# ScalarE takes half of the first row scalings in two stages, and two squares move from the dilated stage into the next one

## The chip, the cores and the metric

The kernel runs on one core of one Trainium2 chip. The core has five engines that run side by side: TensorE (PE, matrix products and transposes), VectorE (DVE), ScalarE (ACT), GpSimd (POOL) and SyncE (SP), which issues the transfers here. Each engine works through its own list of instructions strictly in the order in which they stand, and waits at a semaphore until another engine has counted it up. The metric is the time of one execution on the device in microseconds (us); lower is better.

## The reference, cut to what matters

Two groups of 512 tokens of width 1024 go through two layers with the same weights. Each layer normalizes its input rows, mixes tokens, and adds the result to the rows:

```
def rms_norm(x, g):
    xf = x.astype(jnp.float32)
    y = xf * lax.rsqrt(jnp.mean(xf * xf, axis=-1, keepdims=True) + RMS_EPS)
    return (y * g.astype(jnp.float32)).astype(x.dtype)

for i in range(DEPTH):                       # DEPTH = 2
    h = rms_norm(x, norm_g[i])
    y = dilated_mixer(h, ...) if i % N_MIXERS == 0 else mla_mixer(h, ...)
    x = x + y
return rms_norm(x, final_norm_g)
```

Layer 0 is the dilated-window attention with 8 heads and 3 dilations, layer 1 the latent attention, whose input projection gives 384 query latents, 256 key/value latents, 32 rotary columns and a gate of 1024. The change is about the two norms at the front of the two layers: for each row the sum of squares, the reciprocal root, and the scaling of the row.

## The kernel before, in words

The activations stay in `X`, 8 tiles of 128 rows by 1024 columns (`NT` = 8): tiles 0 to 3 are the first group (b = 0), tiles 4 to 7 the second (b = 1). All products are in float32 split into a high and a low part (`HI`, `LO`), three products for each.

The program has three blocks that matter here, with all engines meeting between one and the next: `stage_a` (dilated attention), `stage_b_in` (second norm, latents and gates) and `stage_b_heads` (the heads of the latent attention).

Each norm goes through these steps. ScalarE squares a row tile and sums it along the row (`square`, `last_square`: ACTIVATE with an accumulator, L324 and L472). VectorE's `rate` makes the mean of it (L489, L1156), GpSimd the power -0.5 (L293, L1053). VectorE's `scale(b, c)` multiplies the row tiles of group b by it, columns 0 to 511 for c = 0 and 512 to 1023 for c = 1, into `scaled_x`: four instructions of 128x512 for each call (L498, L1165). TensorE transposes them, four 128x128 blocks for each of 8 column blocks k (L749, L1281). ScalarE takes the high part out of each transposed block with the gain (`norm_turn`, hTh L330, hTbh L1081), VectorE the low part (hTl L505, hTbl L1175), and the projections may then use block k. In `stage_a`, `x_scaled` counts the calls of `scale`; in `stage_b_in` a semaphore of that name does the same.

In `stage_a` GpSimd also makes the low part of the first weight block (wl, L296), right behind the first power. After the eighth head a written list, `LAST_TURNS`, sets the order of the last output rows, the squares of the rows and the first mean of the second norm. Its squares of tiles 0 to 3 feed the mean and power of group 0 still in this block; the squares of tiles 4 to 7 end the list, each behind the last two output halves of its tile (L662 is VectorE's add of such a half to `X`).

In `stage_b_in` SyncE first issues the transfer of the weights of the query latents (1.5 MB, L1021) and then four small ones: three columns of gains (L1023) and the rotary table (L1024). ScalarE and VectorE wait for the four small ones (`small_loaded`) before their first `norm_turn`. ScalarE then alternates for k = 0 to 7 between `norm_turn(0, k)` and `split_w(0, k)`, the high part of the weights of block k (wbh, L1074). VectorE's list is `rate(1)`, `scale(0, 0)`, `scale(0, 1)`, the eight `norm_turn(0, k)`, `scale(1, 0)`, `scale(1, 1)`. GpSimd's list is what the change does not touch, and it stands in this order:

```
            pool.wait_ge(mean_ready, 1)
            pool.tensor_tensor(rstd[:, cols], ms[:, cols], minus_half[:, cols], ALU.pow).then_inc(rstd_ready, 1)
            pool.memset(key_rope, 0.0).then_inc(zeroed, 1)
            pool.wait_ge(zeroed, 1)
            for k in range(KT):
                cols = slice(k * CQ, (k + 1) * CQ)
                pool.wait_ge(w_hi, k + 1)
                pool.tensor_tensor(w[LO][:, cols], raw[:, cols], w[HI][:, cols], ALU.subtract).then_inc(w_split, 1)
```

The eight subtractions are the low parts of the same weights (wbl, L1059). `mean_ready` is counted by `rate(1)`.

TensorE transposes the eight column blocks of group 0 (`norm_turns(0, 0)`, `norm_turns(0, 1)`; from the fifth block on each waits until VectorE has taken the block four before it), and then makes the latents row tile by row tile (`latent_rows(0, i)`, L1298): for each k it waits for `turn_taken` and for `w_split` k + 1, and multiplies three times 128x384. The result of a row tile is squared by ScalarE (L1090).

Of the kernel before, what the change touches and what calls it, by code (L numbers as in the profile page):

```python
# [13 lines left out]
ACT = mybir.ActivationFunctionType  # L14
# [3 lines left out]
D = 1024  # L18
KT = D // P
S = 512  # L20
NB = 2
QT = S // P
NT = NB * QT
HALF = D // 2
# [78 lines left out]
              ("row", 2), ("row", 3), ("weigh", 1, 2), ("row", 4), ("row", 5), ("weigh", 1, 3), ("gated", 1),  # L103
              ("square", 0), ("row", 6), ("row", 7), ("square", 1), ("square", 2), ("square", 3), ("rate", 0)]
for i_last in range(NT // 2, NT):
    LAST_TURNS += [("row", 2 * i_last), ("row", 2 * i_last + 1), ("square", i_last)]


def row_no(h, r):
# [47 lines left out]
def stage_a(nc, io, X, after, ident, minus_half, x_loaded):  # L157


    with ExitStack() as ctx:  # L160
# [3 lines left out]
        def sem(name):  # L164
            return ctx.enter_context(nc.semaphore(name))
# [17 lines left out]
        ss = sb("ss", [P, NT])  # L183
# [19 lines left out]
        squared = sem("squared")  # L203
        mean_ready = sem("mean_ready")
        rstd_ready = sem("rstd_ready")
        x_scaled = sem("x_scaled")
        raw_loaded = [sem(f"raw_loaded{i}") for i in range(2)]
        bias_loaded = sem("bias_loaded")
        w_hi = sem("w_hi")
# [107 lines left out]
        def _(act):  # L317
# [3 lines left out]
            def square(i):  # L321

                act.wait_ge(x_loaded[i], 16)
                act.activation(junk[i], X[:, i, :], ACT.Square, accum_out=ss[:, i:i + 1]).then_inc(squared, 1)  # L324
# [8 lines left out]
            def split_weights(h, name):  # L333

                k, slot = PROJ.index(name), block_slot(name)
                act.wait_ge(raw_loaded[slot], h * 80 + 16 * (k // 2 + 1))

                if not (is_first(h) and k < 2):
                    act.wait_ge(proj_done[1], proj_no(h, name) - 1)
                act.activation(w[HI][:, slot, :], raw[:, slot, :], ACT.Copy).then_inc(w_hi, 1)  # L340
# [58 lines left out]
            for i in range(QT):  # L399
                square(i)  # L400
            split_weights(0, "q0")
            square(QT)
            square(QT + 1)
            act.wait_ge(g_loaded, 16)
# [79 lines left out]
        def _(dve):  # L484
# [6 lines left out]
            def scale(b, c):  # L491

                cols = slice(c * HALF, (c + 1) * HALF)
                if b:
                    dve.wait_ge(turned, (c + 1) * KT // 2)
                for j in range(QT):
                    i = b * QT + j
                    ins = dve.tensor_scalar(scaled_x[:, j, cols], X[:, i, cols], rstd[:, i:i + 1], None, ALU.mult)  # L498
                ins.then_inc(x_scaled, 1)
# [240 lines left out]
        def _(pe):  # L740
            def norm_turns(b, ks):
                for k in ks:
                    n = b * KT + k
                    if k % (KT // 2) == 0:
                        pe.wait_ge(x_scaled, 2 * b + k // (KT // 2) + 1)
                    if n >= 4:
                        pe.wait_ge(turn_taken, n - 3)
                    for j in range(QT):
                        ins = pe.transpose(norm_ps[n % 4][:, j * P:(j + 1) * P],  # L749
                                           scaled_x[:, j, k * P:(k + 1) * P], ident[:, :])  # L750
                    ins.then_inc(turned, 1)
# [178 lines left out]
def stage_b_in(nc, io, X, after, ident, minus_half, keep):  # L930

    cT, kT, gateT = keep["cT"], keep["kT"], keep["gateT"]
    with ExitStack() as ctx:
# [3 lines left out]
        def sem(name):  # L937
            return ctx.enter_context(nc.semaphore(name))
# [26 lines left out]
        raw_loaded = sem("b_raw_loaded")  # L965
        mean_ready = sem("b_mean_ready")
        rstd_ready = sem("b_rstd_ready")
        x_scaled = sem("b_x_scaled")
        turned = sem("b_turned")
        turn_hi = sem("b_turn_hi")  # L970
        turn_taken = sem("b_turn_taken")
# [97 lines left out]
        @block.scalar  # L1069
        def _(act):  # L1070
            def split_w(c, k):
                act.wait_ge(raw_loaded, 16 * (c + 1))
                cols = slice(k * widths[c], (k + 1) * widths[c])
                act.activation(w[HI][:, cols], raw[:, cols], ACT.Copy).then_inc(w_hi, 1)  # L1074

            def turn(n, dst, scale=None):
                act.wait_ge(turned, n + 1)
                if scale is None:
                    act.activation(dst, turn_ps[n % 4][:, :], ACT.Copy).then_inc(turn_hi, 1)
                else:  # L1080
                    act.activation(dst, turn_ps[n % 4][:, :], ACT.Copy, scale=scale).then_inc(turn_hi, 1)  # L1081

            def norm_turn(b, k):
                turn(b * KT + k, hT[HI][:, k, b * S:(b + 1) * S], g_col[:, k:k + 1])

            def square(c, i):
                n = c * NT + i
                act.wait_ge(lat_done, n + 1)
                cols = (CQ, CKV)[c]
                act.activation(latent(c, i), proj_ps[n % 4][:, 0:cols], ACT.Square,  # L1090
                               accum_out=stat[:, 0, c, i:i + 1]).then_inc(lat_squared, 1)

            def latent_turn(c, b, k):
                turn((TQ, TKV)[c] + b * ktiles[c] + k, cT[c][HI][:, k, b * S:(b + 1) * S],
                     (gq_col, gkv_col)[c][:, k:k + 1])

            def split_gate(g):
                act.wait_ge(graw_loaded[GATES[g]], 16)
                if g < 2:
                    act.wait_ge(lat_done, (g + 1) * NT)  # L1100
                else:
                    act.wait_ge(gate_done, 2 * (g - 1))
                act.activation(gw_all(HI, g), gateT[:, GATES[g], :], ACT.Copy).then_inc(g_hi, 1)

            act.wait_ge(small_loaded, 64)
            for k in range(KT):
                norm_turn(0, k)
                split_w(0, k)
            square(0, 0)
            square(0, 1)  # L1110
            for k in range(4):
                norm_turn(1, k)
            square(0, 2)
            for k in range(4, KT):
                norm_turn(1, k)
            for i in range(3, NT - 1):
                square(0, i)
            act.wait_ge(lat_done, NT)
            for k in range(KT):
                split_w(1, k)  # L1120
            square(0, NT - 1)
            for k in range(KQ):
                latent_turn(0, 0, k)
            for i in range(NT):
                square(1, i)
                if i == 2:
                    split_gate(0)
            split_gate(1)
            for c in range(2):
                for b in range(NB):  # L1130
                    for k in range(ktiles[c]):
                        if c or b:
                            latent_turn(c, b, k)
            for b in range(NB):
                n = TR + b
                act.wait_ge(turned, n + 1)
                for par in range(2):
                    ins = act.activation(kT[HI][B_NOPE:B_QK, par, b, :], turn_ps[n % 4][B_NOPE:B_QK, :], ACT.Copy)
                ins.then_inc(turn_hi, 1)
            for n in range(KT):  # L1140
                for b in range(NB):
                    act.wait_ge(gate_done, 2 * n + b + 1)
                    act.activation(gateT[:, GATES[n], b * S:(b + 1) * S], proj_ps[(2 * n + b) % 4][:, :], ACT.Exp,
                                   scale=-1.0).then_inc(gate_exp, 1)
                if n + 2 < KT:
                    split_gate(n + 2)
                if n == 2:
                    act.wait_ge(next_loaded, 32)
                    act.activation(w[HI][:, first_q], keep["raw_q"][:, :], ACT.Copy).then_inc(first_hi, 1)
                    act.activation(w[HI][:, first_kv], keep["raw_kv"][:, :], ACT.Copy).then_inc(first_hi, 1)  # L1150

        @block.vector
        def _(dve):
            def rate(b):
                cols = slice(b * QT, (b + 1) * QT)
                dve.tensor_scalar(ms[:, cols], ss[:, cols], 1.0 / D, RMS_EPS, ALU.mult, ALU.add).then_inc(mean_ready, 1)  # L1156

            def scale(b, c):

                cols = slice(c * HALF, (c + 1) * HALF)  # L1160
                if b:
                    dve.wait_ge(turned, (c + 1) * KT // 2)
                for j in range(QT):
                    i = b * QT + j
                    ins = dve.tensor_scalar(scaled_x[:, j, cols], X[:, i, cols], rstd[:, i:i + 1], None, ALU.mult)  # L1165
                ins.then_inc(x_scaled, 1)
# [11 lines left out]
            def norm_turn(b, k):  # L1178
                cols = slice(b * S, (b + 1) * S)
                turn(b * KT + k, hT[HI][:, k, cols], hT[LO][:, k, cols], g_col[:, k:k + 1])  # L1180
# [18 lines left out]
                dve.wait_ge(g_hi, g + 1)  # L1199
                dve.tensor_tensor(gw_all(LO, g), gateT[:, GATES[g], :], gw_all(HI, g), ALU.subtract).then_inc(g_split, 1)  # L1200

            rate(1)
            scale(0, 0)
            scale(0, 1)
            dve.wait_ge(small_loaded, 64)
            for k in range(KT):
                norm_turn(0, k)
            dve.wait_ge(rstd_ready, 1)
            scale(1, 0)
            scale(1, 1)  # L1210
# [65 lines left out]
        def _(pe):  # L1276
# [6 lines left out]

            def norm_turns(b, c):
                pe.wait_ge(x_scaled, 2 * b + c + 1)
                for k in range(c * KT // 2, (c + 1) * KT // 2):
                    turn(b * KT + k, [scaled_x[:, j, k * P:(k + 1) * P] for j in range(QT)])

# [812 lines left out]
```

## Time and profile before

| | |
|---|---|
| median of 3 runs | 1795.48 us (1794.8 to 1795.95) |
| the profiled execution | 1794.99 us |
| its span, first to last instruction | 1793.2 us |
| PE busy | 1726.0 us (96%) |
| DVE busy | 1103.4 us (62%) |
| ACT busy | 723.8 us (40%) |
| POOL busy | 410.7 us (23%) |
| mean granted TensorE clock | 0.991 of full speed |

Stage A runs from the start to about 1177 us, the block with the second norm from there, the heads of the latent attention behind it. An engine's busy share is an average over these. What an edit is worth is read from the stretch that it touches: at 11 to 20 us and at 1175 to 1200 us the other engines work and TensorE waits in places. In a row of the trace the idle time of an engine just ahead of an instruction stands in brackets, with the instruction or the transfer that ended it.

### The profile page before, as it was taken

What the parts mean: (1) busy time and instruction counts of PE and PEld (TensorE: products, weight loads), DVE (VectorE), ACT (ScalarE), POOL (GpSimd) and SP (SyncE); (2) the same over time, 40 slices, a digit from 0 to 9 for tenths busy, and PEclk for the clock granted to TensorE, in tenths of its full rate; (3) what the DMA queues carried; (4) which work ended last, traced back from release to release, by engine and by line L of the source; (5) the groups of instructions that cost most, each with busy time, mean ns of one, the idle gap of its engine ahead of it and who ended that gap; (6) DMA issues with size and microseconds to landing.
All of it is one profiled execution on the core that took longest, in us unless ns stands there. A gap on an engine that the chain in (4) does not pass through costs nothing. (4 is left out here: it accounts for less than half of the span.)

```text
span 1793.2 us, 24677 instructions
## 1 busy us (share of the span) xinstructions
PE 1726.0 (96%) x8720; PEld 1454.9 (81%) x8720; DVE 1103.4 (62%) x1973; ACT 723.8 (40%) x1465; POOL 410.7 (23%) x325
## 2 busy tenths in 40 slices
PE   6999999999999999999999999979998999999996
PEld 5888888888888888888888888769786788888884
DVE  5444555455445446356355454663897898989988
ACT  5232322322312312322232232252315877777775
POOL 1002002002002001000200200121004877777772
PEclk9999999999999999999999999999999999999998
DMA  4111011112012111111111101020100000000002
GB/s 164 43 64 48 29 39 63 36 36 71 23 35 70 35 35 58 35 35 58 47 35 58 48 24 36 1 83 31 59 0 27 27 27 26 26 26 20 6 13 112
DMA packets 23241, 76.75 MB, mean 43 GB/s; under 512 B 3088, under 2 KB 3216, under 8 KB 22928
## 3 DMA queue, kind: packets, MB, share of 16 engines
q1 hardware_dynamic: 23184, 75.98, 12.5%
q8 instruction: 37, 0.61, 0.1%
q14 instruction: 20, 0.16, 0.0%
HBM read 71.77 MB, written 4.19 MB: 42 GB/s over the span
## 5 line engine op out<-in xcount | busy, mean ns | idle before, releaser
L766 PE MATMUL bankA<-hTh,wh 128*128 128x512 f32 x1280 | 505.8, 395 | 0.4 <-DVE hTl L505 0.4
L766 PE MATMUL bankA<-hTh,wl 128*128 128x512 f32 x1280 | 498.8, 390 | 0.0
L766 PE MATMUL bankA<-hTl,wh 128*128 128x512 f32 x1280 | 498.6, 390 | 0.0
L304 POOL TENSOR_TENSOR prob<-prob,wt_blk 128x1024 f32<-128x1024 f32 x16 | 42.9, 2684 | 1047.5 <-DVE wt_blk L650 1047.5
L766 PEld LDWEIGHTS bankA<-hTh,wl 128*128 128x128 f32 x1280 | 240.2, 188 | 51.0
L766 PEld LDWEIGHTS bankA<-hTh,wh 128*128 128x128 f32 x1280 | 240.6, 188 | 50.4 <-issue 3.5
L766 PEld LDWEIGHTS bankA<-hTl,wh 128*128 128x128 f32 x1280 | 240.7, 188 | 46.5
L555 DVE TENSOR_TENSOR qk<-bankA,qk 128x512 fp32r<-128x512 f32 x96 | 66.4, 691 | 337.4 <-ACT qk L370 337.4
L370 ACT ACTIVATE qk<-bankA 128x512 fp32r<-128x512 f32 x96 | 57.2, 596 | 421.3 <-PE bankA L766 356.5
L531 DVE TENSOR_TENSOR wl<-raw,wh 128x1024 fp32r<-128x1024 f32 x78 | 98.8, 1267 | 32.4 <-ACT wh L340 29.9
L1607 POOL TENSOR_TENSOR probb<-probb,inv 128x512 f32<-128x512 f32 x96 | 100.0, 1042 | 46.5 <-DVE inv L1789 40.5
L662 DVE TENSOR_TENSOR X<-bankA,X 128x512 f32<-128x512 f32 x128 | 83.9, 685 | 41.2 <-PE bankA L865 41.2
L389 ACT ACTIVATE prob<-prob,negmax 128x256 f32<-128x256 f32 x128 | 63.5, 497 | 93.5 <-DVE negmax L622 93.5
L538 DVE TENSOR_TENSOR pTl<-bankA,pTh 128x512 fp32r<-128x512 f32 x64 | 42.8, 688 | 88.8 <-ACT pTh L354 88.8
L1793 DVE TENSOR_TENSOR pTbl<-bankB,pTbh 128x512 fp32r<-128x512 f32 x128 | 86.9, 685 | 14.7 <-ACT pTbh L1707 13.1
L1696 ACT ACTIVATE probb<-bankB,negmaxb 128x512 f32<-128x512 f32 x128 | 87.5, 688 | 9.6 <-DVE negmaxb L1782 8.4
L1707 ACT ACTIVATE pTbh<-bankB 128x512 fp32r<-128x512 f32 x128 | 75.4, 596 | 30.7 <-PE bankB L1906 30.0
L1782 DVE TENSOR_REDUCE negmaxb<-bankB 128x1 f32<-128x512 f32 x128 | 86.3, 680 | 1.3 <-PE bankB L1895 1.0
L1821 DVE TENSOR_TENSOR X<-bankB,X 128x512 f32<-128x512 f32 x128 | 84.4, 680 | 2.8 <-PE bankB L1942 2.7
L340 ACT ACTIVATE wh<-raw 128x1024 fp32r<-128x1024 f32 x80 | 84.3, 1054 | 0.1
L1906 PEld LDWEIGHTS bankB<-ident,probb 128*128 128x128 f32 x512 | 63.0, 140 | 17.3 <-issue 1.9
L1906 PE MATMUL bankB<-ident,probb 128*128 128x128 f32 x512 | 75.1, 272 | 1.1 <-ACT probb L1703 0.9
(228 smaller groups left out, 3457.6 us busy)
## 6 DMA issues: line engine op xcount, KB each, us to landing
raw<-a_w_in SPq DMA_DIRECT2D x80, 512.0 KB, 3.3
bias<-alibi SPq DMA_DIRECT2D x8, 512.0 KB, 4.5
raw_out<-a_w_out SPq DMA_DIRECT2D x8, 512.0 KB, 5.3
gateT<-b_w_gate SPq DMA_DIRECT2D x8, 512.0 KB, 4.1
raw_o<-b_w_out SPq DMA_DIRECT2D x16, 256.0 KB, 2.6
raw_q<-b_w_q SPq DMA_DIRECT2D x8, 384.0 KB, 3.9
X<-x_prompt SPq DMA_DIRECT2D x4, 512.0 KB, 5.3
X<-x_sample SPq DMA_DIRECT2D x4, 512.0 KB, 8.6
```

Of the source, the lines that this page charges most:

```text
L340: act.activation(w[HI][:, slot, :], raw[:, slot, :], ACT.Copy).then_inc(w_hi, 1)
L531: dve.tensor_tensor(w[LO][:, slot, :], raw[:, slot, :], w[HI][:, slot, :], ALU.subtract).then_inc(w_split, 1)
L555: dve.tensor_tensor(lo, ps, hi, ALU.subtract).then_inc(proj_taken[b], 1)
L662: dve.tensor_tensor(X[:, n, cols], banks[r % len(banks)][:, :], X[:, n, cols], ALU.add).then_inc(row_taken, 1)
L766: ins = pe.matmul(proj_ps[b][:, :], w[a][:, slot, k * P:(k + 1) * P], hT[c][:, k, b * S:(b + 1) * S], start=(i == 0), stop=(i == last))
L1607: pool.tensor_tensor(tile, tile, inv[:, u, t:t + 1].to_broadcast([P, S]), ALU.mult).then_inc(prob_ready, 1)
L1696: act.activation(prob[:, u % 2, t, :], ps[:, :], ACT.Exp, bias=negmax[:, u, t:t + 1], accum_out=total[:, u, t:t + 1]).then_inc(ring_taken[ ...
L1707: act.activation(pT[HI][:, kb % 2, :], turn_ps[turning(p, s)[1]][:, :], ACT.Copy).then_inc(turn_hi, 1)
L1782: dve.tensor_reduce(negmax[:, u, t:t + 1], ps[:, :], AX.X, ALU.max, negate=True).then_inc(negmax_ready, 1)
L1793: dve.tensor_tensor(pT[LO][:, kb % 2, :], turn_ps[turning(p, s)[1]][:, :], pT[HI][:, kb % 2, :], ALU.subtract).then_inc(turn_taken, 1)
L1821: dve.tensor_tensor(X[:, i, cols], ps[:, :], X[:, i, cols], ALU.add).then_inc(ring_taken[slot], 1)
L1906: ins = pe.transpose(turn_ps[bank][:, t * P:(t + 1) * P], prob[:, u % 2, t, kb * P:(kb + 1) * P], ident[:, :])
```

## The change

Three edits, in the words of the code:

- In `stage_a`, ScalarE scales columns 0 to 511 of row tiles 2 and 3, behind its split of the first weight block, and VectorE's `scale(0, 0)` shrinks to tiles 0 and 1. `scale(0, 1)` stays with VectorE whole. TensorE's first transposes wait for `x_scaled_too` as well.
- In `stage_b_in`, ScalarE scales row tiles 2 and 3 of group 0 in both column halves at the head of its list, and VectorE's `scale(0, 0)` and `scale(0, 1)` shrink to tiles 0 and 1.
- The squares of tiles 6 and 7 leave `LAST_TURNS`. ScalarE makes them in `stage_b_in`, behind `split_w(0, 2)` and `split_w(0, 3)`. `rate(1)` needs them and moves on VectorE from the head of its list to behind `norm_turn(0, 5)`. GpSimd's list stays as it is.

```diff
 for i_last in range(NT // 2, NT):
-    LAST_TURNS += [("row", 2 * i_last), ("row", 2 * i_last + 1), ("square", i_last)]
+    LAST_TURNS += [("row", 2 * i_last), ("row", 2 * i_last + 1)]
+    if i_last < NT - 2:
+        LAST_TURNS += [("square", i_last)]
...
             split_weights(0, "q0")
+            act.wait_ge(rstd_ready, 1)
+            for j in range(QT // 2, QT):
+                ins = act.activation(scaled_x[:, j, 0:HALF], X[:, j, 0:HALF], ACT.Copy, scale=rstd[:, j:j + 1])
+            ins.then_inc(x_scaled_too, 1)
             square(QT)
...
-                for j in range(QT):
+                for j in range(QT // 2 if (b, c) == (0, 0) else QT):
...
+                    if b == 0 and k == 0:
+                        pe.wait_ge(x_scaled_too, 1)
...
+            for c in range(2):
+                cols = slice(c * HALF, (c + 1) * HALF)
+                for j in range(QT // 2, QT):
+                    ins = act.activation(scaled_x[:, j, cols], X[:, j, cols], ACT.Copy, scale=rstd[:, j:j + 1])
+                ins.then_inc(x_scaled_too, 1)
             act.wait_ge(small_loaded, 64)
             for k in range(KT):
                 norm_turn(0, k)
                 split_w(0, k)
+                if k in (2, 3):
+                    i = NT - 4 + k
+                    if k == 3:
+                        act.wait_ge(x_squared, 1)
+                    act.activation(early[:, 0:D], X[:, i, :], ACT.Square,
+                                   accum_out=ss[:, i:i + 1]).then_inc(x_squared, 1)
...
-                for j in range(QT):
+                for j in range(QT if b else QT // 2):
...
-            rate(1)
             scale(0, 0)
             scale(0, 1)
             dve.wait_ge(small_loaded, 64)
             for k in range(KT):
                 norm_turn(0, k)
+                if k == KT - 3:
+                    dve.wait_ge(x_squared, 2)
+                    rate(1)
...
                 pe.wait_ge(x_scaled, 2 * b + c + 1)
+                if b == 0:
+                    pe.wait_ge(x_scaled_too, c + 1)
```

## Rows read from the trace of the kernel before

**Rows 1.** Windows by stage: busy us (instructions) by engine, clock, DMA share, GB/s.
```profile
core 0: us, PE busy (x) PEld busy (x) DVE busy (x) ACT busy (x) POOL busy (x), PEclk, DMA share, GB/s
200.00:600.00 400.00, 396.66 (x1963) 334.27 (x1962) 204.53 (x383) 108.33 (x217) 28.61 (x12) 1.00 0.14 45
1200.00:1230.00 30.00, 30.00 (x189) 29.85 (x188) 11.78 (x25) 9.63 (x26) 3.04 (x6) 1.00 0.12 41
```

**Rows 2.** Timeline of the start: start us, duration us, engine, line, operation, [idle before].
```profile
11.10 2.34 POOL L296 TENSOR_TENSOR wl<-raw,wh 128x1024 fp32r<-128x1024 f32 x1
11.16 2.56 DVE L498 TENSOR_SCALAR prob<-X,rstd 128x512 f32<-128x512 f32 x1 [1.15 <-POOL rstd L293]
13.64 0.47 DVE L498 TENSOR_SCALAR prob<-X,rstd 128x512 f32<-128x512 f32 x1
14.44 0.47 DVE L498 TENSOR_SCALAR prob<-X,rstd 128x512 f32<-128x512 f32 x1
12.55 1.06 ACT L324 ACTIVATE valh<-X 128x1024 fp32r<-128x1024 f32 x1
16.18 1.48 ACT L330 ACTIVATE hTh<-bankA,g_col 128x512 fp32r<-128x512 f32 x2 [2.48 <-PE bankA L749]
14.96 3.68 PE L749 MATMUL bankA<-ident,prob 128*128 128x128 f32 x16 [14.96 <-DVE prob L498]
```

**Rows 3.** Timeline where stage A ends and the next block begins.
```profile
1175.48 0.68 DVE L662 TENSOR_TENSOR X<-bankA,X 128x512 f32<-128x512 f32 x1
1176.19 1.06 ACT L472 ACTIVATE prob<-X 128x1024 f32<-128x1024 f32 x1
1177.16 0.19 ACT L472 ACTIVATION_READ_ACCUMULATOR prob<-X 128x1 f32 x1
1177.60 0.34 SPq L1021 DMA_DIRECT2D gateT<-b_w_cq  x1
1184.70 0.69 ACT L1081 ACTIVATE hTbh<-bankB,gb_col 128x512 fp32r<-128x512 f32 x1 [7.35 <-DMA rope_tab<-rope_tok]
```

**Rows 4.** Timeline of ScalarE and VectorE in the second norm, and two squares back to back.
```profile
1166.92 1.04 ACT L472 ACTIVATE prob<-X 128x1024 f32<-128x1024 f32 x1
1167.96 1.04 ACT L472 ACTIVATE prob<-X 128x1024 f32<-128x1024 f32 x1
1192.17 0.56 ACT L1074 ACTIVATE wbh<-gateT 128x384 fp32r<-128x384 f32 x1
1190.37 0.75 DVE L1175 SCALAR_TENSOR_TENSOR hTbl<-bankB,gb_col,hTbh 128x512 fp32r<-128x512 f32 x1 [0.24 <-ACT hTbh L1081]
```

**Rows 5.** Timeline of GpSimd in the second norm, and the product that waits for it.
```profile
1177.89 1.17 POOL L1053 TENSOR_TENSOR row_rstd<-row_ms,minus_half 128x4 f32<-128x4 f32 x1 [5.43 <-DVE row_ms L1156]
1179.02 1.26 POOL L1054 MEMSET gateT<- 128x1024 f32 x1
1185.94 7.88 POOL L1059 TENSOR_TENSOR wbl<-gateT,wbh 128x384 fp32r<-128x384 f32 x8 [5.66 <-ACT wbh L1074]
1193.97 0.41 PE L1298 MATMUL bankB<-wbh,hTbh 128*128 128x384 f32 x1 [0.22 <-POOL wbl L1059]
```

**Rows 6.** Timeline: VectorE and GpSimd in each other's way, at three places.
```profile
1179.31 1.26 DVE L1165 TENSOR_SCALAR gateT<-X,row_rstd 128x512 f32<-128x512 f32 x1
1193.02 1.08 DVE L1165 TENSOR_SCALAR gateT<-X,row_rstd 128x512 f32<-128x512 f32 x1
1141.42 1.90 POOL L304 TENSOR_TENSOR prob<-prob,wt_blk 128x1024 f32<-128x1024 f32 x1
1142.53 1.86 DVE L656 TENSOR_TENSOR w_outl<-raw_out,w_outh 128x1024 fp32r<-128x1024 f32 x1 [4.90 <-ACT w_outh L347]
1143.27 2.88 POOL L304 TENSOR_TENSOR prob<-prob,wt 128x1024 f32<-128x1024 f32 x1
```

**Rows 7.** Windows: the granted clock around two gaps of TensorE; columns as in rows 1.
```profile
1142.00:1145.00 3.00, 0.26 (x3) 0.02 (x1) 2.47 (x3) 1.47 (x3) 3.00 (x2) 1.00 0.00 0
1147.00:1149.00 2.00, 1.44 (x7) 1.36 (x7) 1.28 (x2) 0.60 (x1) 0.00 (x0) 0.50 0.00 0
1149.00:1151.00 2.00, 2.00 (x11) 2.00 (x10) 0.19 (x1) 0.60 (x1) 0.00 (x0) 0.50 0.00 0
1151.00:1153.00 2.00, 2.00 (x16) 2.00 (x16) 0.72 (x2) 0.60 (x1) 0.00 (x0) 0.80 0.00 0
```

**Rows 8.** Timeline: ScalarE's squares that follow latent rows, and a later wait of TensorE.
```profile
1194.77 0.49 ACT L1090 ACTIVATE early<-bankB 128x384 f32<-128x384 f32 x1 [2.03 <-PE bankB L1298]
1198.93 0.49 ACT L1090 ACTIVATE early<-bankB 128x384 f32<-128x384 f32 x1 [3.58 <-PE bankB L1298]
1283.96 0.50 PE L1319 MATMUL bankB<-hTbh,wbh 128*128 128x512 f32 x1 [2.36 <-DVE wbl L1200]
```

More of the change, by code:

```diff
@@ L205, in stage_a @@
         rstd_ready = sem("rstd_ready")
-        x_scaled = sem("x_scaled")
+        x_scaled, x_scaled_too = sem("x_scaled"), sem("x_scaled_too")
         raw_loaded = [sem(f"raw_loaded{i}") for i in range(2)]
@@ L967, in stage_b_in @@
         rstd_ready = sem("b_rstd_ready")
-        x_scaled = sem("b_x_scaled")
+        x_scaled, x_scaled_too, x_squared = sem("b_x_scaled"), sem("b_x_scaled_too"), sem("b_x_squared")
         turned = sem("b_turned")
```

## The prediction

> **What bounds the kernel now.** I read the windows by stage first. TensorE is busy for 396.66 of 400 us in the middle of stage A, and for all 30.00 us of the stretch behind the second norm's first group [rows 1]. In such stretches TensorE alone sets the time, so whatever starts it earlier or later ahead of them is passed on one to one. The edits touch two places ahead of such stretches: the start, where TensorE has nothing to do until 14.96 us [rows 2], and the border to the second norm, 1175 to 1195 us. For both I read the timelines engine by engine and asked, at each product, which wait ended last. At the start it is VectorE's scalings. At the border three things lie in series: the end of stage A, set by ScalarE's last square [rows 3]; the landing of the small transfers issued behind it, for which ScalarE waits 7.35 us [rows 3]; and then a belt of ScalarE, VectorE and GpSimd working block by block, whose last link, GpSimd's low part of weight block 7, releases the product at 1193.97 [rows 5]. Scaling the first rows is not in that series: it is done long before the transfers land at 1184.70.
>
> The sum is made against the profiled execution, 1794.99 us (span 1793.2 and 1.8 outside it). It lies 0.5 below the median shown, 1795.48.
>
> **Edit 1, the start.** VectorE's first scaling begins at 11.16 and takes 2.56 us instead of 0.47, because GpSimd's subtraction (11.10 to 13.44) is in its way; the others follow 0.40 apart, the fourth ends at 14.91, and TensorE starts at 14.96 [rows 2]. With two instead of four, the second ends at 13.64 + 0.47 = 14.11, and TensorE starts at 14.16: 2 x 0.40 = 0.8 us earlier. ScalarE's two scalings are not in the trace in this form. A 128x1024 square takes 1.06 [rows 2], and the 128x384 weight copy 0.56 [rows 4], so one of 128x512 lies between 0.5 and 1.06; I take 0.6, nearest to the row of 384 columns. They begin with the power, at about 11.15, and end by 12.4 (13.3 at the upper bound), ahead of VectorE's 14.11 in both cases. Behind them on ScalarE stand two squares, which move from 13.7 to about 14.9. The next user, the first high part, then has its block at 16.18 - 0.8 = 15.4 [rows 2], so this slack of 0.5 us hides them; at the upper bound they would give back 0.4 of the gain. The transposes run at the 1.2 GHz level (16 of them 0.21 us apart), and if the rise to 2.4 GHz came no earlier than before, the 0.8 us brought forward would be worth half. So the edit is worth 0.4 to 0.8; I take 0.8. The stretch behind is TensorE's [rows 1], so it arrives at the border whole.
>
> **Edit 3a, the end of stage A.** VectorE's last add ends at 1176.16, the last square runs from 1176.19 to 1177.35, and SyncE's first issue follows at 1177.60 [rows 3]. Without squares 6 and 7, the add is last, and the next block begins 1177.35 - 1176.16 = 1.2 us earlier. The transfers are issued earlier by the same, and their landing moves from 1184.70 to 1183.5. This gain would be given in full, did nothing behind it change.
>
> **Edit 2, scaling at the border.** It takes four VectorE scalings of about 0.4 off, and puts four of 0.6 on ScalarE, 2.4 us inside the 7.35 us for which it waits for transfers [rows 3]. Worth nothing: TensorE is done with the first four blocks earlier, and then waits longer. The cover leaves 7.35 - 2.4 = 4.9 us, so nothing comes of it even at 1.06 each.
>
> **Edit 3b, two squares in ScalarE's belt.** Two squares back to back are 1.04 apart [rows 4], so every high part from block 4 on comes 2 x 1.04 = 2.1 us later in the belt, and 2.1 - 1.2 = 0.9 later by the clock. Weight block 7 is ready on ScalarE at 1192.73 + 0.9 = 1193.6. By itself this costs 0.9. The new waits on ScalarE and VectorE are met when they are reached: square 7 ends near 1189.7, VectorE asks for it at 1192.0.
>
> **Edit 3c, the mean that GpSimd waits for.** This is the step that decides. `rate(1)` moves behind `norm_turn(0, 5)`, but GpSimd's list begins with the wait for it. Queued behind that wait are the power (1.13 to the next start), the clearing of the rotary tile, and all eight low parts of the weights, 7.88 us [rows 5]; and TensorE's latent rows cannot begin block 0 without the first of them. In before, the mean was there at 1177.8 and the eight ran from 1185.94, step by step with ScalarE. Now:
> - VectorE's low part of block 5 ended at 1190.37 + 0.75 = 1191.12 [rows 4]; with the 0.9 from above it ends at 1192.0. The mean takes 0.17: 1192.2.
> - The power: 1.1, to 1193.3. The clearing took 1.26 [rows 5], of which some 0.37 was a wait for the VectorE scaling in flight until 1179.39, so 0.9 alone (1.26 at most): 1194.25.
> - The eight low parts alone are 7.9 us, with 1202.1 as their end. But VectorE now comes to its eight scalings of group 1 at 1194.0, right at their start. Where both meet, the rows show them taking turns: a scaling started at 1179.31 was held to the end of the clearing (1.26 instead of 0.47), another at 1193.02 until GpSimd's last low part ended (1.08); and at 1142.53 VectorE's subtraction got in at the end of one GpSimd product although the next was ready, which then took 2.88 instead of 1.90 [rows 6]. Taking turns, each of the eight low parts waits for one scaling of 0.40: 8 x 0.40 = 3.2. The last ends at 1205.3, against 1193.82 in before. That is 11.5 us later, with the 1.2 and the 0.9 in it.
>
> The Trainium skill, "SBUF — State Buffer", section Who interferes with whom, says that a VectorE instruction in a two-port mode and GpSimd hold one shared pair of ports for a whole instruction each, by order of issue, and that the other blocks. These rows agree (2.56, 1.26 and 1.08 us for 0.47). Whether by that rule VectorE's eight go first or in turn, the sum is the same 11.5; only a GpSimd that kept the ports would end at 1202.1.
>
> **TensorE's clock.** Between its last transpose (about 1190) and the first low part (1195.6) TensorE stands for more than 5 us, and then gets one block of three products each 1.4 us. After a gap of 2.88 us in 1142 to 1145 the granted clock was 0.50, and it was still 0.50 in windows in which TensorE was busy 1.44 and 2.00 of 2 us; it rose in the window from 1151 [rows 7]. So I expect the 1.2 GHz level through the eight blocks (three products there are about 1.0, less than GpSimd's 1.4, so free of cost) and for some microseconds into the next row tile, which takes 1198.93 - 1194.77 = 4.16 us at full clock [rows 8]. The last block costs 0.5 more, and I take 2 us more at half speed, of which half is lost: 0.5 + 1.0 = 1.5. Bounds: 0 (clock already up), and 0.5 + 3.7 = 4.2 (7.4 us at half speed).
>
> **Sum.** -0.8 (start) + 11.5 (border) + 1.5 (clock) = +12.2: 1794.99 + 12.2 = 1807.2 us, 0.7% slower. VectorE's scaling of group 1 is late too (about 1199.5 for its first half), but TensorE needs it only after two row tiles, at about 1210. The transfer of the key/value weights is issued behind the eighth low part, at about 1205.4 instead of 1193.85; it is used at 1227 in before and some 11 later now, so that stays hidden. TensorE's next wait of note is for VectorE at 1283.96, 2.36 us [rows 8]; VectorE's chain ahead of it starts from TensorE's own transposes and shifts with them, so it takes up nothing.
>
> **Rivals.**
> - *GpSimd keeps the ports* once it has them, and the scalings wait until 1202.1: +8.3 at the border, so -0.8 + 8.3 + 1.5 = +9.0, 1804.0 us. For it: VectorE was held in all four meetings shown. Against: GpSimd's 2.88 for 1.90 at 1143.27, where VectorE got in between two of its products.
> - *The clock stays low for long*: the upper bound of 4.2 in place of 1.5, 1809.9 us. For it: rows 7 at a busy share of 72%. Against: none of the stretches behind is short of work for TensorE.
> - *The queue behind the mean doesn't matter, no change*: GpSimd's low parts run ahead of the wait. Then ScalarE's belt binds: block 7 at 1193.6, its low part at 1194.65 against 1193.82, +0.8, and -0.8 from the start: 1795.0. Against: the order of GpSimd's list, and nothing in the trace shows an engine passing a wait.
> - *The other side, faster*: the same, and TensorE does not need the low parts at the belt's pace, so the 1.2 us from the end of stage A are kept: 1794.99 - 0.8 - 1.2 = 1793.0. It decides at 1193.97: this holds only if TensorE's wait for low part 7 there (0.22 us [rows 5]) has 0.9 us of slack behind it, which a full 30.00 us of 30 denies.
>
> **How the numbers follow.** Forecast 0.72 (its own range 1805.5 to 1809.0); ports kept 0.14; clock low for long 0.08; no change 0.03; faster 0.02; a rest of 0.01 beyond. About 0.2%, 3.6 us, is what can be told from no change. The range takes in ports kept and the clock's upper bound, with 1.5 us below the first for a clock that costs nothing: 1802.5 to 1810.0. Faster by over 0.2% needs 1791.9 or less, which no case gives, so it keeps 0.01; within 0.2% has the no-change and the faster case and a little for a hold that is made up later, 0.05; slower 0.94.
>
> **What would show it.** Right: TensorE's first transpose at 14.2 and the last add of stage A followed by SyncE's issue within 0.4 us; GpSimd idle at the border until about 1191.4 (all border times 0.8 earlier than above, for the start), its eight low parts taking about 11 us with VectorE's scalings at 1.4 each instead of 0.40; the first latent row's square near 1205.5 instead of 1194.77; TensorE at clock 0.5 there. Wrong: low parts that start at about 1184, or a border that ends within 2 us of before.

## The result, and the profile after

The changed kernel takes 1803.13 us (median of 6 runs, 1802.79 to 1804.03), the kernel before 1795.68 beside it (6 runs): ratio 1.0043, 95% interval [1.003, 1.0056], 7.5 us slower. The direction and the place were as forecast. The size was put at 12.2, and 1803.13 lies outside the forecast's own range of 1805.5 to 1809.0; it is nearest to the 1804.0 of the rival "GpSimd keeps the ports", whose mechanism the trace denies (below).

The head of the page of the changed kernel: the same work (before: PE 1726.0 us), in a span 8.0 us longer.

```profile
span 1801.2 us, 24677 instructions
PE 1727.4 (96%) x8720; PEld 1454.7 (81%) x8720; DVE 1105.3 (61%) x1967; ACT 727.0 (40%) x1471; POOL 411.0 (23%) x325
```

Timeline of TensorE at the start of the changed kernel; the line numbers have moved (L774 is the product, L757 the transpose).

```profile
14.20 3.68 PE L757 MATMUL bankA<-ident,prob 128*128 128x128 f32 x16 [14.20 <-DVE prob L504]
17.52 0.78 PE L774 MATMUL bankA<-hTh,wh 128*128 128x512 f32 x1
18.10 0.63 PE L774 MATMUL bankA<-hTl,wh 128*128 128x512 f32 x1
18.52 0.63 PE L774 MATMUL bankA<-hTh,wl 128*128 128x512 f32 x1
19.60 0.48 PE L774 MATMUL bankA<-hTh,wh 128*128 128x512 f32 x1
```

And the same stretch of the kernel before.

```profile
18.29 0.61 PE L766 MATMUL bankA<-hTh,wh 128*128 128x512 f32 x1
18.74 0.40 PE L766 MATMUL bankA<-hTl,wh 128*128 128x512 f32 x1
18.98 0.39 PE L766 MATMUL bankA<-hTh,wl 128*128 128x512 f32 x1
19.56 0.48 PE L766 MATMUL bankA<-hTh,wh 128*128 128x512 f32 x1
```

TensorE starts 0.76 us earlier than in [rows 2], and leads by 0.77 at its first product. But that product and the two behind it are 0.58 and 0.42 apart, at the 1.2 GHz level, where before they are 0.45 and 0.24: here the clock rose only after 19 us, before by 18.7. At the first product of block 1 the lead is gone: 19.60 against 19.56.

The border, engine by engine in order of time; the lines answer to [rows 3], [rows 5] and [rows 8]. L1175 is the mean, L1061 the power, L1062 the clearing, L1067 the low parts, L1184 VectorE's scaling, L1098 the square behind a finished latent row.

```profile
1176.59 0.34 SPq L1029 DMA_DIRECT2D gateT<-b_w_cq  x1
1183.54 0.69 ACT L1089 ACTIVATE hTbh<-bankB,gb_col 128x512 fp32r<-128x512 f32 x1 [4.35 <-DMA rope_tab<-rope_tok]
1191.94 0.16 DVE L1175 TENSOR_SCALAR row_ms<-row_ss 128x4 f32<-128x4 f32 x1
1192.18 1.01 POOL L1061 TENSOR_TENSOR row_rstd<-row_ms,minus_half 128x4 f32<-128x4 f32 x1 [19.55 <-DVE row_ms L1175]
1193.13 0.95 POOL L1062 MEMSET gateT<- 128x1024 f32 x1
1194.16 9.08 POOL L1067 TENSOR_TENSOR wbl<-gateT,wbh 128x384 fp32r<-128x384 f32 x8
1195.39 0.66 PE L1321 MATMUL bankB<-wbh,hTbh 128*128 128x384 f32 x1 [5.21 <-POOL wbl L1067]
1203.39 0.41 PE L1321 MATMUL bankB<-wbh,hTbh 128*128 128x384 f32 x1 [0.39 <-POOL wbl L1067]
1204.19 0.49 ACT L1098 ACTIVATE early<-bankB 128x384 f32<-128x384 f32 x1 [10.56 <-PE bankB L1321]
1208.38 0.49 ACT L1098 ACTIVATE early<-bankB 128x384 f32<-128x384 f32 x1 [3.61 <-PE bankB L1321]
```

GpSimd is idle for 19.55 us until the mean comes. All that stands behind that wait in its list starts there, and TensorE waits 5.21 us for the first low part. The eighth is done at 1203.24 instead of 1193.82. The first latent row's square is 9.4 us later than in [rows 8].

Behind the border the lag is 9.4 us up to the gate stage (the part of the block that makes the gates), and 7.9 to 8.1 from there to the end. What lies between is one wait of TensorE, in both kernels 2.4 us long. First the windows behind it in the kernel before (it ends at 1283.96 [rows 8]; the clock is the third number from the end), then the end of the wait in the changed kernel, then its windows.

```profile
1284.00:1286.00 2.00, 2.00 (x7) 1.57 (x8) 1.97 (x2) 0.00 (x0) 0.00 (x0) 0.73 0.00 0
1286.00:1288.00 2.00, 2.00 (x6) 1.55 (x5) 1.97 (x2) 0.00 (x0) 0.00 (x0) 0.50 0.00 0
```

```profile
1293.41 0.50 PE L1342 MATMUL bankB<-hTbh,wbh 128*128 128x512 f32 x1 [2.37 <-DVE wbl L1219]
```

```profile
1293.00:1295.00 2.00, 1.59 (x7) 1.31 (x8) 1.97 (x3) 0.00 (x0) 0.00 (x0) 1.00 0.00 0
1295.00:1297.00 2.00, 2.00 (x11) 1.62 (x10) 2.00 (x1) 0.00 (x0) 0.00 (x0) 1.00 0.00 0
```

Before ran some 3 us at half clock there, the changed kernel none: 1.6 us of the lag come back in these two executions. The change has no part in it that the runs show. Of the eleven kernels profiled without added work in this wait, the clock fell there in six (before, the mean late alone, the low parts first, the start alone, the transposes alone, and group 1 scaled by ScalarE) and stayed up in five.

### The profile page after: what moved, and what is told of

Read it like the earlier page. It is cut to its first block and busy times, and to the rows that moved or that the text cites. A ratio compares the mean times of both kernels' runs of the same rounds, so it can differ in the third digit from the quotient of the medians.

```text
span 1801.2 us, 24677 instructions
## 1 busy us (share of the span) xinstructions
PE 1727.4 (96%) x8720; PEld 1454.7 (81%) x8720; DVE 1105.3 (61%) x1967; ACT 727.0 (40%) x1471; POOL 411.0 (23%) x325
## 5 line engine op out<-in xcount | busy, mean ns | idle before, releaser
L774 PE MATMUL bankA<-hTh,wh 128*128 128x512 f32 x1280 | 506.0, 395 | 0.4 <-DVE hTl L511 0.4
L774 PE MATMUL bankA<-hTh,wl 128*128 128x512 f32 x1280 | 499.1, 390 | 0.0
L774 PE MATMUL bankA<-hTl,wh 128*128 128x512 f32 x1280 | 499.1, 390 | 0.0
L774 PEld LDWEIGHTS bankA<-hTh,wh 128*128 128x128 f32 x1280 | 240.6, 188 | 50.7 <-issue 3.5
L774 PEld LDWEIGHTS bankA<-hTh,wl 128*128 128x128 f32 x1280 | 240.5, 188 | 50.8
L774 PEld LDWEIGHTS bankA<-hTl,wh 128*128 128x128 f32 x1280 | 240.9, 188 | 46.3
```

The lines of the kernel that those rows point to most:

```text
L774: ins = pe.matmul(proj_ps[b][:, :], w[a][:, slot, k * P:(k + 1) * P], hT[c][:, k, b * S:(b + 1) * S], start=(i == 0), stop=(i == last))
```

## The experiments

Each was timed beside the kernel before on the same chip, and each ratio is to that. Medians of the kernel before differ by up to 0.8 us between the three sets (1794.76, 1795.17, 1795.59). So I read the terms of the border from the profiles, by one measure that leaves out what happened earlier: from ScalarE's first high part, when the transfers have landed, to its first square of a finished latent row.

| kernel | landed | first square | between | more than before |
|---|---|---|---|---|
| before | 1184.70 | 1194.77 | 10.07 | |
| second edit alone | 1185.95 | 1196.01 | 10.06 | 0.0 |
| squares ahead of the transfers | 1183.31 | 1193.60 | 10.29 | 0.2 |
| low parts first | 1183.04 | 1195.37 | 12.33 | 2.3 |
| mean late alone | 1185.05 | 1203.63 | 18.58 | 8.5 |
| changed, group 1 scaled by ScalarE | 1183.61 | 1202.92 | 19.31 | 9.2 |
| changed | 1183.54 | 1204.19 | 20.65 | 10.6 |

**The mean late, and nothing else.**

```diff
-            rate(1)
             scale(0, 0)
...
                 norm_turn(0, k)
+                if k == KT - 3:
+                    rate(1)
```

> The kernel before with one line moved: rate(1) stands behind norm_turn(0, 5) on VectorE, the squares and scalings stay where they were. Theory 'held queue': the mean is made at about 1191.2 instead of 1177.7, the power and the clearing end at about 1193.2, the eight low parts then run at 1.14 each against VectorE's scalings as in the changed kernel, the last ends near 1202.3 against 1193.82 in before: +8.5 at the border, 1803 to 1804.5 us in all. Rival 'the two squares in ScalarE's belt are the cost': they are not here, so the time is that of before, 1795.7 within 0.5.

Measured: 1804.28 us (4 runs, 1801.35 to 1805.1), ratio 1.0048 [1.0033, 1.0063]. One line moved makes the kernel as slow as the whole change. GpSimd's lines:

```profile
1191.62 1.01 POOL L1053 TENSOR_TENSOR row_rstd<-row_ms,minus_half 128x4 f32<-128x4 f32 x1 [18.79 <-DVE row_ms L1156]
1193.61 9.08 POOL L1059 TENSOR_TENSOR wbl<-gateT,wbh 128x384 fp32r<-128x384 f32 x8
```

The held queue is shown, at 8.5 us; in it are some 1.3 for taking turns with VectorE, measured further down. The changed kernel has 2.1 more by the table, which are the two squares, and 1.2 less for the earlier end of stage A, so it should be the slower one by 0.9. That its median is the lower one agrees with what lies behind the border in the two profiles: the changed kernel gets 1.6 back in the gate stage, the one with the mean late alone gets nothing there and loses another 1.6 near 1370 us, where its granted clock takes another course. These are single executions.

**The hold taken away.** GpSimd's list begins with the clearing and the eight low parts; the wait for the mean and the power stand behind them.

```diff
-            pool.wait_ge(mean_ready, 1)
-            pool.tensor_tensor(rstd[:, cols], ms[:, cols], minus_half[:, cols], ALU.pow).then_inc(rstd_ready, 1)
             pool.memset(key_rope, 0.0).then_inc(zeroed, 1)
...                                              # the eight low parts
+            pool.wait_ge(mean_ready, 1)
+            pool.tensor_tensor(rstd[:, cols], ms[:, cols], minus_half[:, cols], ALU.pow).then_inc(rstd_ready, 1)
```

> The changed kernel with GpSimd's list reordered in the second norm: clearing and the eight low parts first, then the wait for the mean and the power. Theory 'held queue': the hold is gone; what is left is ScalarE's belt, two squares (2.1 us) against 1.2 us from the end of stage A, so the last low part ends some 0.8 later than in before: 1795.5 to 1796.7 us. Rival 'squares are the cost': 1803 as in the changed kernel. Second question, group 1's scaling late (power at about 1195.7, first half scaled by 1197.5): TensorE needs it only at 1199.5, so no wait there; if this is wrong, a wait of up to 2 us ahead of the second group's transposes.

Measured: 1795.7 us (11 runs), ratio 1.0004 [0.9995, 1.0013].

```profile
1184.29 2.92 POOL L1064 TENSOR_TENSOR wbl<-gateT,wbh 128x384 fp32r<-128x384 f32 x3 [7.29 <-ACT wbh L1082]
1188.22 1.00 POOL L1064 TENSOR_TENSOR wbl<-gateT,wbh 128x384 fp32r<-128x384 f32 x1 [1.01 <-ACT wbh L1082]
1190.24 3.98 POOL L1064 TENSOR_TENSOR wbl<-gateT,wbh 128x384 fp32r<-128x384 f32 x4 [1.02 <-ACT wbh L1082]
1194.18 1.01 POOL L1067 TENSOR_TENSOR row_rstd<-row_ms,minus_half 128x4 f32<-128x4 f32 x1
```

The low parts follow ScalarE again, with two holes of 1.0 where ScalarE squares: 2.3 us by the table, where edit 3b was priced at 2.1, against 1.2 from the earlier end of stage A. Group 1's scaling, late by the power at 1194.18, held up nothing.

**The squares where ScalarE waits anyway.** They move ahead of `small_loaded`, and `rate(1)` right behind VectorE's first scalings.

```diff
+            for i in (NT - 2, NT - 1):
+                if i == NT - 1:
+                    act.wait_ge(x_squared, 1)
+                act.activation(early[:, 0:D], X[:, i, :], ACT.Square,
+                               accum_out=ss[:, i:i + 1]).then_inc(x_squared, 1)
             act.wait_ge(small_loaded, 64)
```

> The changed kernel with the two squares moved ahead of ScalarE's wait for the small transfers, and rate(1) right behind VectorE's first scalings. ScalarE idles there for 4.35 us in the changed kernel, the two squares take 2.1. Theory 'held queue, and the end of stage A is worth its 1.2 us': the mean is there at about 1181.5, the belt runs as in before but starts 1.0 to 1.2 us earlier: 1794.2 to 1795.0 us, a gain of 0.7 to 1.5. Rival 'the transfers land no earlier' (the gain of 1.2 is lost in landing time): 1795.7. Rival 'squares are the cost wherever they stand in this block': above 1797.

Measured: 1791.17 us (11 runs, 1790.58 to 1794.45), ratio 0.9982 [0.9973, 0.9991]: faster than both kernels.

```profile
1179.92 1.06 ACT L1121 ACTIVATE early<-X 128x1024 f32<-128x1024 f32 x1
1183.31 0.69 ACT L1089 ACTIVATE hTbh<-bankB,gb_col 128x512 fp32r<-128x512 f32 x1 [2.25 <-DMA rope_tab<-rope_tok]
1184.56 7.88 POOL L1067 TENSOR_TENSOR wbl<-gateT,wbh 128x384 fp32r<-128x384 f32 x8 [1.30 <-ACT wbh L1082]
```

After scalings and squares ScalarE still waits 2.25 us for the transfers, and the low parts take 7.88 as in [rows 5]. So the end of stage A is worth its 1.2 us once nothing behind it is held. The median gained 3.6, more than I expected. In the profile 1.1 to 1.4 of 2.8 is the border, and the rest is the clock in the gate stage, full in this execution. That the clock stayed up is luck as far as the runs show, and how much of the median it is, is not settled.

**What taking turns costs GpSimd.** ScalarE makes the eight scalings of group 1; VectorE has none.

```diff
+            act.wait_ge(rstd_ready, 1)
+            for c in range(2):
...
+                    ins = act.activation(scaled_x[:, j, cols], X[:, QT + j, cols], ACT.Copy,
+                                         scale=rstd[:, QT + j:QT + j + 1])
...
-            dve.wait_ge(rstd_ready, 1)
-            scale(1, 0)
-            scale(1, 1)
```

> The changed kernel, and ScalarE, idle for 10.6 us there, makes the eight scalings of group 1 in VectorE's place. It measures what taking turns at the shared place costs GpSimd. By the changed kernel's trace (a low part every 1.14 us, VectorE's scaling every 1.14): without VectorE a low part every 0.98, the eight end 8 x 0.16 = 1.3 us earlier, at about 1202.0 instead of 1203.24: 1801.5 to 1802.2 us. The prediction's size for it (each low part longer by a whole scaling, 0.40): 3.2 us earlier, 1800 us. If GpSimd were not slowed by VectorE at all: 1803.1.

Measured: 1802.87 us (4 runs), ratio 1.0045 [1.003, 1.006], above the 1801.5 to 1802.2 expected. The whole time can't be told from the changed kernel's: at the border its profile is 1.3 ahead, as expected, but its clock fell in the gate stage, and the changed kernel's did not. The rows at the border tell. First its low parts, then, of the changed kernel, one low part and two scalings.

```profile
1194.25 7.73 POOL L1067 TENSOR_TENSOR wbl<-gateT,wbh 128x384 fp32r<-128x384 f32 x8
```

```profile
1195.21 1.18 POOL L1067 TENSOR_TENSOR wbl<-gateT,wbh 128x384 fp32r<-128x384 f32 x1
1195.45 1.22 DVE L1184 TENSOR_SCALAR gateT<-X,row_rstd 128x512 f32<-128x512 f32 x1
1196.59 1.22 DVE L1184 TENSOR_SCALAR gateT<-X,row_rstd 128x512 f32<-128x512 f32 x1
```

Alone, eight low parts take 7.73; in turns with VectorE 9.08, 1.35 more, not 3.2. The engines do take turns, one each every 1.14 us. A low part comes every 0.97 alone, so a scaling of 0.40 between two of them costs 0.17. By this sum some 0.74 of each low part (1.14 - 0.40) keeps VectorE out, and the rest of it passes beside VectorE's work.

**The start, with and without a risen clock.** Three kernels: before with the first edit alone; before with TensorE's list headed by 70 transposes of the identity; and both.

```diff
+            for n in range(70):
+                pe.transpose(bank[7][:, 0:P], ident[:, :], ident[:, :])
```

> The kernel before with the first edit alone (ScalarE scales tiles 2 and 3 of the first column half at the start). TensorE's first transpose at 14.20 instead of 14.96. Theory 'the clock takes it back': TensorE runs at the 1.2 GHz level until about 19 us whenever it began, so by 20 us the lead is 0.1 or less and the time is 1795.7 within 0.4. The prediction: the lead of 0.8 stays, 1794.9.

> The kernel before with 70 transposes of the identity put at the head of TensorE's list, into a bank that nothing reads before its first use: work that only brings the clock up before 14.96. Theory 'the clock takes it back': the first 16 real transposes are 0.11 apart instead of 0.21, the first product starts at about 17.75 (bound by the high and low parts) instead of 18.29, and its blocks run at full clock: 0.4 to 1.0 us less, 1794.7 to 1795.3. Rival 'the clock does not matter at the start, the belt of high and low parts does': 1795.7.

> The same 70 transposes together with the first edit. Theory 'the clock takes it back': with the clock up already the edit's 0.76 is kept whole, so by 20 us this kernel leads the one with the transposes alone by 0.7 to 0.8, 1794.0 to 1794.5 us. Rival: the lead vanishes here too, behind the squares that ScalarE must make between the high parts: equal to the one with the transposes alone.

Measured: the edit alone 1794.41 us (11 runs), ratio 0.9997 [0.9988, 1.0006]; the transposes alone 1794.39 (11 runs), 0.9997 [0.9988, 1.0006]; both 1793.28 (11 runs), 0.9988 [0.9979, 0.9997]. Only both together are clear of no change. TensorE in the three, in this order:

```profile
14.29 3.29 PE L755 MATMUL bankA<-ident,prob 128*128 128x128 f32 x16 [14.29 <-DVE prob L502]
17.34 0.48 PE L772 MATMUL bankA<-hTh,wh 128*128 128x512 f32 x1
18.47 0.48 PE L772 MATMUL bankA<-hTh,wh 128*128 128x512 f32 x1
```

```profile
15.04 1.97 PE L749 MATMUL bankA<-ident,prob 128*128 128x128 f32 x16 [2.36 <-DVE prob L498]
18.62 0.48 PE L766 MATMUL bankA<-hTh,wh 128*128 128x512 f32 x1
```

```profile
14.24 1.97 PE L755 MATMUL bankA<-ident,prob 128*128 128x128 f32 x16 [1.01 <-DVE prob L502]
17.83 0.48 PE L772 MATMUL bankA<-hTh,wh 128*128 128x512 f32 x1
```

Block 1 begins at 19.56 in before, 19.60 in the changed kernel, 18.47 in the first of these with the very same edit. In that one the clock was up by 17.3 us. So the same edit came out as nothing in one execution and as 1.1 in another: my theory here, that the clock always takes it back, fell, and the prediction's 0.4 to 0.8 was too narrow for a single execution. With the clock up beforehand the edit is worth 18.62 - 17.83 = 0.79 at this place.

The other profiles say what it is worth on average. I read how far each has got at 23 us, by one high part of ScalarE, against the kernel before. Four kernels with the old start (before among them) lie at 0, 0.08, 0.34 and 1.01 us behind, mean 0.36; the six with the first edit and no transposes added at the start lie at 0.04, 0.02, -0.16, -0.39, -0.70 and -1.10 (minus is ahead), mean -0.38. The old start alone scatters by 1 us, and the means are 0.74 apart, close to the 0.8 of the prediction.

But such a lead does not arrive at the border whole. The kernel with both leads the one with the transposes alone by 0.88 us at 1142 us and by 0.13 at 1156, and SyncE's first issue comes at 1176.11 against 1176.23. In between the granted clock is down in both, and in the leading one it comes back later (0.65 against 0.93 in 1150:1152). That is one pair of executions.

**The second edit alone.** ScalarE scales tiles 2 and 3 of group 0 at the border (the diff is in the change above).

> The kernel before with the second edit alone (ScalarE scales tiles 2 and 3 of group 0 at the border). Both theories and the prediction: worth nothing, 1795.7 within 0.4, since ScalarE waits 7.35 us for the small transfers there and TensorE waits behind it. If ScalarE's scalings delayed its belt, its first high part would start later than 1184.7.

Measured: 1795.34 us (10 runs), ratio 0.9999 [0.999, 1.0009], and 10.06 between landing and square: worth nothing, as all said. (Its landing is 1.25 later than in before; it is already 1.01 behind at 23 us, where the two kernels are the same.)

**The wait in the gate stage filled.** The same lines added to before and to the changed kernel.

```diff
             def gate_rows(g):
+                if g == 2:
+                    pe.wait_ge(turn_taken, TR)
+                    for n in range(18):
+                        pe.transpose(turn_ps[0][:, 0:P], ident[:, :], ident[:, :])
```

> The kernel before with 18 transposes of the identity (0.11 each, 2 us) put into TensorE's wait of 2.36 us ahead of the third gate block (1283.96), into a bank that is free there. Theory 'what the changed kernel gave back behind the border is TensorE's clock after this wait': before runs at the 1.2 GHz level from 1284 to 1288 (granted 0.62 there) and loses 1.5 us, the changed kernel does not. With the wait filled, the clock stays at 1.00 there and the time falls by up to 1.5: 1793.5 to 1795 us. Rival 'something else is made up behind the border': as before, 1795.2.

> The changed kernel with the same 18 transposes in the same wait. Theory as above: the changed kernel's profile had full clock there anyway, so its profile stays at 9.2 to 9.6 us over the filled kernel before at every step behind the border, and the medians are 8.5 to 9.7 apart, about 1803. Rival: they are 7.5 to 8 apart as without the transposes.

Measured: before with it 1794.66 (11 runs), ratio 0.9999 [0.999, 1.0008]; changed with it 1803.18 (5 runs), ratio 1.0044 [1.0031, 1.0058]. TensorE in before with it:

```profile
1281.44 2.13 PE L1313 MATMUL bankB<-ident 128*128 128x128 f32 x18
1283.96 0.50 PE L1323 MATMUL bankB<-hTbh,wbh 128*128 128x512 f32 x1 [0.40 <-DVE wbl L1200]
```

Its window behind the wait, at full clock:

```profile
1284.00:1288.00 4.00, 4.00 (x18) 3.27 (x19) 3.93 (x3) 0.00 (x0) 0.00 (x0) 1.00 0.01 4
```

With the wait filled the clock is 1.00 there in both profiles, and they stay 8.6 to 8.9 us apart from the border to the end; the medians are 8.5 apart, against 7.5 unfilled. I had expected 9.2 to 9.6 in the profiles: between landing and square there are the same 10.6 us (20.67 against 10.07), but this execution of the changed kernel had 0.7 of lead left from the start, the other none. That agrees with a lag made at the border and given back in part by the clock. But the interval of the first ratio holds 1.0, so over many runs the gain of the filling is not shown: its profile led by 1.56 behind the wait and lost 1.2 of it in the next block.

**Both gains together.** Squares ahead of the transfers with the 70 transposes, and then with the 18 too.

> The changed kernel with the two squares ahead of ScalarE's wait for the transfers, and 70 transposes of the identity at the head of TensorE's list. Theory: the two gains are in different places and add: 1.2 at the border and 1.5 to 2.0 at the start (the kernel with the transposes and the first edit led before by 1.7 at 23 us), 1791 to 1793 us. Rival 'the earlier start is lost on the way': no better than the kernel without the transposes, 1791.2 to 1794.5.

> All three: squares ahead of the transfers, 70 transposes at the start, 18 in the wait of the gate stage. Theory: the clock is up in both places in every run, 1790.5 to 1792 us and less spread between runs. Rival: equal to the one without the 18.

Measured: 1791.12 us (11 runs, 1790.3 to 1792.34), ratio 0.9977 [0.9968, 0.9986]; with the 18, 1791.14 us (11 runs, 1790.54 to 1792.14), ratio 0.9978 [0.9969, 0.9987]. Both beat before by 4 us, and their medians lie 12 below the changed kernel's. Against the one without the transposes (0.9982) the gain is inside the intervals, so that the two gains add is not shown. That the runs lie closer together hangs on a single one, the 1794.45 of the other. The 18 add nothing.

## Why the prediction was right in kind and 4 us too large

The sum holds the border right and the terms around it less so, and the measured total lies within 1 us of "GpSimd keeps the ports" (1804.0) by coincidence: VectorE's scalings did run between the low parts. Step by step:

- **What bounds, and where it decides: right.** The hold of GpSimd's list behind the mean was the cost, alone 8.5 us. The mean came at 1191.94, forecast 1191.4 to 1192.2, and the low parts began where they were put.
- **End of stage A, 1.2: right.** SyncE's issue is 1.0 earlier; stage A's last add was 0.16 later in this execution (1176.32), so the edit gave 1.17.
- **Edit 2, nothing: right.** Shown by itself.
- **Edit 3b, two squares: right.** 2.1 us by one pair of the table (changed against mean late alone), 2.3 by the other (low parts first against before).
- **Taking turns, mis-sized.** The step "each of the eight low parts waits for one scaling of 0.40: 8 x 0.40 = 3.2" counted the scaling whole on top of the low part. It measured 1.35. The rows had it: in [rows 6] the scaling that was held at 1193.02 ended at 1194.10, only 0.28 behind the end of GpSimd's last low part (1193.82), though a scaling takes 0.47. Part of it ran beside the low part already.
- **The clock in the belt, mis-sized.** 1.5 was forecast on a belt of 1.4 us per block, with TensorE idle for 28% of it. At 1.14 per block it had no idle time at half clock, and the clock rose inside the belt. It cost nothing: the first row's square is 0.95 behind the last low part in both kernels. The two windows in the changed kernel:

```profile
1198.00:1200.00 2.00, 2.00 (x7) 1.36 (x6) 2.00 (x2) 0.00 (x0) 2.00 (x3) 0.50 0.00 0
1200.00:1202.00 2.00, 1.76 (x7) 1.16 (x6) 2.00 (x3) 0.00 (x0) 2.00 (x2) 0.86 0.00 0
```

- **The start, 0.8: right on average, 0.0 in this profile,** by the clock's late rise. The step "it arrives at the border whole" was wrong: lead gets lost, or made, where the clock is down ahead of the end of stage A.
- **"TensorE's next wait of note ... takes up nothing": the time of it, yes, the clock behind it, no.** It gave 1.6 back between these two profiles.

The account in the two profiles: 0.16 to the end of stage A; 9.26 at the border (9.42 in all); -1.4 behind it; 8.0 of span. In the prediction's terms 12.2 - 1.85 (turns) - 1.5 (belt's clock) + 0.8 (start) - 1.6 (gate stage) = 8.05. The 0.8 and the 1.6 are of one pair of executions. How often each kernel's clock falls in the gate stage is not known, so the split of the medians' 7.5 stays open there.

## What to carry to other kernels

When a step is moved later on one engine, read the lists of the engines that wait for it, not only the waits: here a mean of 0.16 us, moved behind the sixth of VectorE's low parts, held eight instructions of GpSimd that had no need of it, and cost 8.5 us. And the two squares that cost 2.1 us in the belt cost 0.2 in the 4.35 us in which their engine waited for a transfer. A gain ahead of TensorE of a microsecond or less may come out as nothing or more than itself, as the clock happens to rise; one profile doesn't tell, the mean over many executions does.

## What the runs showed of the hardware

- A GpSimd product of 1.00 us (128x384, two inputs) and VectorE scalings of 0.40 alternate at 1.14 us, not 1.4: GpSimd is slowed by 0.17 for each scaling, VectorE by 0.74. The Trainium skill ("SBUF — State Buffer", Who interferes with whom) has the pair held for a whole instruction; here VectorE's scaling waits for 0.74 of a low part's 0.97, so "whole" is shorter than the time between starts.
- TensorE's first transposes, at the 1.2 GHz level by their spacing (0.21 against 0.11 with the clock up), stand in windows whose granted clock reads 1.00. At the start of this program the spacing tells, not that column.
- After waits of the same length (2.35 to 2.39 us) in the gate stage the clock fell in six profiles and stayed up in five, and each fall cost about 1.6 us.
- With the same instructions at the start, TensorE was up to 1.0 us further on at 23 us in one execution than in another.
